# Retention queries and gates as seven products of half-size blocks, in one stretch ahead of the retention heads

## What was changed

Eleven jobs of the feed-forward's kind (`MIX_JOBS`: three for the queries of heads 1 to 3, eight for the gates, two tiles each) are done in one stretch between the values of head 0 and its scores. Their results are staged in two halves of `ret_y`, stored to DRAM by SP, and loaded again by ScalarE's queue when a head needs them; silu is then done in place. The sums of token halves `t2_raw` for them are made from `x2_hi + x2_lo` by VectorE ahead of the rotations of head 0. For room, h and the attention's output go to DRAM and come back before the merge. The head loop has no query and no gate result any more: the output weights of the head before and the keys of the head after take their places.

```diff
@@ results() @@
+    for j in range(2):
+        add(("rk", 0, j), 1)
+    for i in range(3):
+        add(("rv", 0, i), 4 * (i == 2))
+    job_results(add, MIX)
     for hd in range(RET_H):
         if hd:
-            add(("rq", hd, 1), 1)
-        for j in range(2):
-            add(("rk", hd, j), 1)
...
+            for i in range(3):
+                add(("rv", hd, i), 4 * (i == 2))
+            for j in range(WR_EARLY):
+                add(("wr", hd - 1, j), j % 2)
         for kt in range(NQ + 1):
             add(("rs", hd, kt))
-        add(("rg", hd, 1), 1)
+        if hd:
+            for j in range(WR_EARLY, KD):
+                add(("wr", hd - 1, j), j % 2)
+        if hd + 1 < RET_H:
+            for j in range(2):
+                add(("rk", hd + 1, j), 1)
         for d in range(4):
             add(("ry", hd, d))
...
+MIX_JOBS = [("rq", hd) for hd in range(1, RET_H)] + [("rg", hd, p) for hd in range(RET_H) for p in range(2)]
+WR_EARLY = 2
+GR_EARLY = 3
@@ SP @@
                 sp.dma_start(w_raw[j][:], w_dram[b // RING, j]).then_inc(s_raw[j], 16)
+                n, second = divmod(b - FFN_FIRST[MIX], 2)
+                n -= 3
+                if second and 0 <= n < len(MIX_JOBS):
+                    for bank in BANKS:
+                        wait_evac(sp, (bank, MIX, n))
+                    sp.dma_start(kept_dram[:, 2 * n:2 * n + 2, :], staged(n)).then_inc(s_kept[n % 2], 16)
@@ ScalarE @@
+            act.wait_ge(s_yaout, 16 * KD)
+            mixer_jobs()
+            gates_in(0)
+            for hd in range(RET_H):
+                if hd:
+                    w_split(BLOCK["rv", hd, 2] + RING + 1)
+                    values_out(hd)
+                    w_split(BLOCK["rv", hd, 2] + RING + 3)
...
+                if hd + 1 < RET_H:
+                    act.dma_start(dec[:], dec_dram[:, hd + 1]).then_inc(s_dec, 16)
+                    queries_in(hd + 1)
+                    ahead(("rk", hd + 1, 0))
+                    keys_out(hd + 1, 0)
+                    ahead(("rk", hd + 1, 1))
+                    keys_out(hd + 1, 1)
+                    w_split(BLOCK["rk", hd + 1, 1] + RING)
+                    for a in range(2):
+                        rotated_high(hd + 1, a)
...
                 for d in range(4):
                     copy_out(("ry", hd, d), ret_y[:, d, :])
...
+                    nc.scalar.activation(buffer[:], buffer[:], ACT.Silu).then_inc(s_rgs, 1)
...
                 rsqrt(("rn", hd), 1.0 / T, T)
+                x_high(4, 0, M, y_hi)
+                if hd + 1 < RET_H:
+                    gates_in(hd + 1)
@@ VectorE @@
+                dve.wait_ge(s_t2raw, KD // 2)
+                for pair in range(KD // 2):
+                    mix_sums(pair)
+                rotate(0, 0)
+                rotate(0, 1)
+                first_sum(i, 0)
+                second_sums(i, 0)
+                mix_sum_low(0)
+                third_sum(i, 0)
+                for pair in range(1, KD // 2):
+                    mix_sum_low(pair)
+                sum_low(i, 0, "S3")
+                sum_low(i, 0, "S4")
+                dve.wait_ge(s_hout, 16 * KD // 2)
+                values_low(0)
+                dve.wait_ge(s_yaout, 16 * KD)
...
+                if hd:
+                    for j in range(WR_EARLY, KD):
+                        ret_out(hd - 1, j)
+                if hd + 1 < RET_H:
+                    rotate(hd + 1, 0)
+                    rotate(hd + 1, 1)
@@ PE @@
+            keys_of(0)
+            wide([("rv", 0, i) for i in range(3)])
+            for n in range(len(MIX_JOBS)):
+                for name in PRODUCTS:
+                    product(MIX, n, name, T // 2, lambda k: mix_tokens(n, name, k))
             for hd in range(RET_H):
                 if hd:
-                    dense(("rq", hd, 1), SEQ, (x2_hi, x2_lo))
...
+                    wide([("rv", hd, i) for i in range(3)], lambda: total(("rn", hd - 1), 8, T))
+                    for j in range(WR_EARLY):
+                        ret_out(hd - 1, j)
...
-                dense(("rg", hd, 1), SEQ, (x2_hi, x2_lo))
+                if hd:
+                    for j in range(WR_EARLY, KD):
+                        ret_out(hd - 1, j)
+                if hd + 1 < RET_H:
+                    keys_of(hd + 1)
...
-                dense(("rg", hd, 2), SEQ, (x2_hi, x2_lo))
-                total(("rn", hd), 8, T)
-                dense(("rg", hd, 3), SEQ, (x2_hi, x2_lo))
-                dense(("rq", hd + 1, 0) if hd + 1 < RET_H else ("gr", 0), SEQ, (x2_hi, x2_lo))
...
+            dense(("gr", 0), SEQ, (x2_hi, x2_lo))
+            total(("rn", RET_H - 1), 8, T)
+            for j in range(1, GR_EARLY):
+                dense(("gr", j), SEQ, (x2_hi, x2_lo))
```

More of the change, by code:

```diff
@@ L215, in job_at, with kept_at @@
 def job_at(i, n):
-    return (i - 1) * len(JOBS) + n
+    return JOB_START[i] + n
+def kept_at(job):
+    return 2 * MIX_JOBS.index(job)
 def product_at(i, n, name):
@@ L243, in before_job, with job_results @@
     return JOBS[n - 1][1] if JOBS[n - 1][0] == kind else None
+def job_results(add, i):
+    add(("wx", i))
+    add(("wy", i))
+    for n in range(len(JOBS_OF[i])):
+        for bank in BANKS:
+            add((bank, i, n), 2 if bank == "pa" else 0)
 def ffn_results(add, i):
@@ L251, in ffn_results @@
         add(("up", i, f), 1)
-    add(("wx", i))
-    add(("wy", i))
-    for n in range(len(JOBS)):
-        for bank in BANKS:
-            add((bank, i, n), 2 if bank == "pa" else 0)
+    job_results(add, i)
     for d in range(KD):
@@ L531 @@
 BLOCKS_PADDED = -(-BLOCKS // RING) * RING
-FFN_FIRST = {i: BLOCK["pa", i, 0] for i in (1, 2)}
-FFN_BLOCKS = 2 * len(JOBS)
-assert FFN_BLOCKS % RING == 0
+FFN_FIRST = {i: BLOCK["pa", i, 0] for i in JOBS_OF}
+FFN_BLOCKS = {i: 2 * len(jobs) for i, jobs in JOBS_OF.items()}
 def ffn_of(b):
-    return next((i for i, first in FFN_FIRST.items() if first <= b < first + FFN_BLOCKS), None)
+    return next((i for i, first in FFN_FIRST.items() if first <= b < first + FFN_BLOCKS[i]), None)
 def whole(b):
-    return b - sum(FFN_BLOCKS for first in FFN_FIRST.values() if b >= first + FFN_BLOCKS)
+    return b - sum(FFN_BLOCKS[i] for i, first in FFN_FIRST.items() if b >= first + FFN_BLOCKS[i])
 def operand_place(i, n, name):
@@ L550, in operand_place, with last_product @@
     return (FFN_FIRST[i] + o // 2) % RING, slice(o % 2 * 512, o % 2 * 512 + 512)
-def last_product(tile):
-    return max(g for g in range(len(PRODUCTS) * len(JOBS)) if g % (2 * RING) // 2 == tile) + 1
+def last_product(i, tile):
+    return max(g for g in range(len(PRODUCTS) * len(JOBS_OF[i])) if g % (2 * RING) // 2 == tile) + 1
 CONST = {}
@@ L1584, in _ @@
+            for j in range(KD):
+                ahead(("wr", RET_H - 1, j))
+            for j in range(GR_EARLY, KD):
+                ahead(("gr", j))
+                if j == GR_EARLY:
+                    x_high(2, 0, M, merged_hi)
+                sigmoid(j)
                 x_high(1, j - 1, M, merged_hi)
@@ L2394, in _ @@
[L2394 to L2403 removed]
+                x1, x2 = (square[j][:, 0:T] if name == "rq" else rk_raw[:, j, :] for j in range(2))
@@ new lines, in f_and_x @@
+                def f_and_x(n, job, name, k):
+                    if job[0] == "down":
+                        if k == ROUND - 1:
+                            pe.wait_ge(s_flo, f_part(i, ROUND * job[1] + k, f_name.get(name, "T")))
+                        return [a[:, k, part_of[name], 0:half] for a in (fo_hi, fo_lo)]
+                    if name in token_part:
+                        odd, c = token_part[name]
+                        return [a[:, 2 * k + odd, c0 + c * half:c0 + c * half + half] for a in (x_hi, x_lo)]
+                    if n == 0:
+                        pe.wait_ge(s_tlo, (i - 1) * KD // 2 + k + 1)
+                    return [a[:, k, TOKEN_SUMS.index(token_sum[name]), 0:half] for a in (ts_hi, ts_lo)]
@@ L2799, in ffn @@
                 for n, job in enumerate(JOBS):
                     for name in PRODUCTS:
-                        product(n, job, name)
+                        product(i, n, name, half, lambda k: f_and_x(n, job, name, k))
                 b1 = BLOCK[("down", i, 0)]
@@ L3225, in stream @@
                 w.reshape(4, P, KD, P)[:, :, j:j + 2].transpose(1, 2, 0, 3).reshape(P, 1024)))
-    for j in range(1, KD):
+    keys_of(0)
+    wide(part("rv", 0, 512))
+    for job in MIX_JOBS:
+        at = job[1] * 256 if job[0] == "rq" else job[1] * 512 + job[2] * 256
+        for j in range(2):
+            turned(part(job[0], at + j * P, P))
+    for hd in range(RET_H):
+        if hd:
+            wide(part("rv", hd * 512, 512))
+            ret_out(hd - 1)
+        if hd + 1 < RET_H:
+            keys_of(hd + 1)
+    for j in range(GR_EARLY):
+        cols(part("gr", j * P, P))
+    ret_out(RET_H - 1)
+    for j in range(GR_EARLY, KD):
         cols(part("gr", j * P, P))
```

597 lines of the change are left out of this document (380 added, 217 removed).

## The program it belongs to

```python
def second_block(...):
    h = h + 0.5 * swiglu(rmsnorm_2(h, ffn1_norm), gate1, up1, down1)
    h = h + hybrid_mixer(rmsnorm_2(h, mix_norm), pos, k_top, w_in, w_ret_out, w_att_out, w_mix_out)
    h = h + 0.5 * swiglu(rmsnorm_2(h, ffn2_norm), gate2, up2, down2)
    return rmsnorm_2(h, final_norm)[:, N_META:]

def hybrid_mixer(u, ...):
    rq, rk, rv, rg, aq, ak, av, iq, ik, iw, g_ret, g_att = split(u @ w_in)   # retention: 4 heads,
    rq = rope(rq); rk = rope(rk) * 256 ** -0.5                              # keys 256, values 512 wide
    yr = retention(rq, rk, rv)                                              # scores * decay @ values, normalised
    yr = (silu(rg) * yr) @ w_ret_out
    ya = dsa_attention(rope(aq), rope(ak), av, rope(iq), rope(ik), iw, k_top) @ w_att_out
    merged = sigmoid(g_ret) * yr + sigmoid(g_att) * ya
    return merged @ w_mix_out
```

## Baseline

| | us |
|---|---|
| median of 3 runs | 1926.14 (1925.92 to 1926.17) |
| the profiled execution | 1926.5 |
| its span | 1924.2 |
| PE busy | 1905.3 (99%) |
| VectorE, ScalarE, GpSimd busy | 1182.2, 988.1, 1016.6 |
| mean granted clock of PE | 0.998 of full |

### Profiler output for the unedited kernel

One profiled execution on the slowest core, in us unless ns is written; L12 is line 12 of the kernel. 1 busy time (PEld: TensorE's weight loads), 2 busy tenths in 40 slices (PEclk: granted clock), 3 DMA queues, 4 the chain that ended last, 5 costly groups with the idle time before them and its releaser, 6 DMA issues.

```text
span 1924.2 us, 31665 instructions
## 1 busy us (share of the span) xinstructions
PE 1905.3 (99%) x11974; PEld 1677.7 (87%) x11974; DVE 1182.2 (61%) x2140; ACT 988.1 (51%) x1746; POOL 1016.6 (53%) x1100
## 2 busy tenths in 40 slices
PE   9999999999999999999999999999999999999998
PEld 6788777899999998789998888888888789999996
DVE  7845776877777757985442353334334367777765
ACT  5634454667676656434443252333334357767663
POOL 6432212588487475553333444454444568858554
PEclk9999999999999999999999999999999999999999
DMA  5221111222333333222221312232222222323332
GB/s 198 88 66 45 45 34 34 75 90 89 112 108 102 107 121 107 73 96 67 67 66 52 119 55 94 77 98 83 83 77 77 88 99 80 118 89 121 104 106 88
DMA packets 49653, 168.36 MB, mean 87 GB/s; under 512 B 6368, under 2 KB 8544, under 8 KB 49504
## 3 DMA queue, kind: packets, MB, share of 16 engines
q1 hardware_dynamic: 46576, 160.85, 25.1%
q10 hardware_dynamic: 2928, 5.51, 0.8%
HBM read 164.24 MB, written 2.10 MB: 86 GB/s over the span
## 4 chain that ended last, share of the span: by engine, by line
PE 92%; DVE 6%; ACT 1%; issue 1%; DMA 0%; POOL 0%; DVEq 0%; ACTq 0%
PE slot L2502 90%; DVE qkv L1726 1%; DVE x_lo L2266 0%; PE slot L2971 0%; DVE xt L2258 0%; DVE x_lo L1972 0%; PE slot L2687 0%; DVE qkv L1723 0%; DVE xt L2005 0%; PE slot L2652 0%; DVE slot L1720 0%; DMA small<-small_in 0%; DVE square L2023 0%; DVE h L2000 0%; DVE xt L1679 0%
## 5 line engine op out<-in xcount | busy, mean ns | idle before, releaser
L3049 POOL TENSOR_TENSOR w_lo<-w_raw,w_hi 128x256 fp32r<-128x256 f32 x744 | 600.1, 841 | 717.0 <-ACT w_hi L985 709.5
L2502 PE MATMUL slot<-x_hi,w_hi 128*128 128x264 f32 (+2 forms) x1384 | 469.4, 339 | 1.1 <-DVE x_lo L2266 0.7
L2502 PE MATMUL slot<-x_hi,w_lo 128*128 128x264 f32 (+2 forms) x1384 | 456.8, 330 | 0.0
L2502 PE MATMUL slot<-x_lo,w_hi 128*128 128x264 f32 (+2 forms) x1384 | 455.9, 329 | 0.0
L3055 POOL TENSOR_TENSOR w_lo<-w_raw,w_hi 128x512 fp32r<-128x512 f32 x168 | 218.4, 1311 | 151.8 <-ACT w_hi L1060 149.4
L2502 PEld LDWEIGHTS slot<-x_hi,w_hi 128*128 128x128 f32 x1384 | 260.3, 188 | 34.2 <-issue 7.6
L2502 PEld LDWEIGHTS slot<-x_lo,w_hi 128*128 128x128 f32 x1384 | 260.2, 188 | 25.2
L2502 PEld LDWEIGHTS slot<-x_hi,w_lo 128*128 128x128 f32 x1384 | 260.5, 188 | 24.0 <-issue 1.4
L985 ACT ACTIVATE w_hi<-w_raw 128x1024 fp32r<-128x1024 f32 x189 | 197.3, 1052 | 142.9 <-PE slot L2502 135.5
L2046 DVE TENSOR_TENSOR w_lo<-slot,w_hi 128x512 fp32r<-128x512 f32 x224 | 154.0, 688 | 95.2 <-ACT w_hi L1060 88.8
L2502 PE MATMUL slot<-x_sums_hi,w_hi 128*128 128x264 f32 (+1 forms) x640 | 180.7, 282 | 1.2 <-issue 1.2
(11 more groups left out here) (411 smaller groups left out, 4194.4 us busy)
## 6 DMA issues: line engine op xcount, KB each, us to landing
w_raw<-weights SPq DMA_DIRECT2D x301, 512.0 KB, 3.2
h<-x_t ACTq DMA_DIRECT2D x4, 512.0 KB, 6.7
dec<-decays ACTq DMA_DIRECT2D x4, 264.0 KB, 3.1
const<-consts SPq DMA_DIRECT2D x1, 576.0 KB, 6.6
at_rot<-rotations ACTq DMA_DIRECT2D x1, 528.0 KB, 4.1
ix_rot<-rotations ACTq DMA_DIRECT2D x1, 528.0 KB, 5.7
rt_rot<-rotations ACTq DMA_DIRECT2D x1, 528.0 KB, 3.6
w_raw<-weights SPq DMA_DIRECT2D x2, 256.0 KB, 4.3
```

Source lines behind the costliest of these rows:

```text
L2502: return nc.tensor.matmul(out, lhsT, rhs, start=start, stop=stop, skip_group_check=onto)
L3049: nc.gpsimd.tensor_tensor(w_lo[j][:, piece], w_raw[j][:, piece], w_hi[j][:, piece].bitcast(F32), ALU.subtract).then_inc(s_lo, pieces)
```

## Measured

The kernel now needs 0.67% more time.

The changed kernel takes 1939.0 us (median of 4 runs, 1938.3 to 1939.7) against 1926.1 of the kernel before: ratio 1.0067, 95% interval 1.0050 to 1.0085. The forecast was 1931.5 us, its range 1920 to 1939. The sign is right, and the time lies at the very end of the range. The profiled execution took 1939.0 us with a span of 1936.8, against 1924.2 before: 12.6 us to be found.

A forecast was written before the change was run, and what follows sets the result against it. The kernel was taken as bound by PE's stream of matmuls (busy 99%). Terms -14.0 + 11.4 + 4.5 + 0.4 + 3.2 = +5.5 us gave 1932.0 against the profiled execution, 1931.5 us as a median; range 1920 to 1939.

The forecast's parts named there:

- Work: PE's stream: 22 query and gate results removed (123.1 us), 11 jobs of 9.92 us added (109.1); net -14.0 us.
- rival D: Jobs miss the feed-forward pace because a store or load stands in SP's queue; 1937 us, chance 0.04.
- Between keys and values: Before the values of heads 1 to 3, PE waits for ScalarE's copies of `ry`; 3 x 3.8 = +11.4 us.
- Entry: Before the first job's first product, PE waits for VectorE's low part of the values; +4.5 us.
- Exit: After the jobs, the next key block's high part and remainder outlast the scores; +0.4 us.
- What costs nothing: Stores and loads of h, attention output and job outputs, and the last head's normalisation, all taken as covered; no cost.
- Clock: Behind the four new waits the granted clock more likely than not falls; 0.8 us each, +3.2 us.
- Rival C: Within the values, the sum of squares becomes late, 3 us in each of three heads; about 1940 us, chance 0.13.
- Rival A: The waits come without a falling clock; +2.3 us, 1928.4 us, chance 0.20.
- rival B: Cover nearly holds, VectorE and GpSimd not in each other's way; waits 3 x 2.4, 1920.2 us, faster, chance 0.18.

The follow-up runs named there:

- held kernels: Kernel before, PE held ahead of the values of heads 1 to 3 by 1, 2, 3 or by 4, 6, 10 dummy ScalarE copies; 1938.7 and 1955.6 us.
- The one with the sum moved back: The one with all four orders, with only the sum of squares put back behind the first weight block of the values; 1933.0 us.
- The one with all four orders: Changed kernel with entry reordered, head 1's queries loaded early, three output copies before the keys' high part, sum of squares one weight block later; 1915.9 us.
- The best version: The one with all four orders, plus first keys in banks 4 and 5 and ScalarE's first-job queue in the order TensorE asks; 1913.5 us.

## Review

### Why the prediction came out as it did, step by step

- **Work**, -14.0 predicted, -14.4 measured; a job 9.92 against 9.88 us. Right, and rival D with it: no store or load broke the pace.
- **Between keys and values**, 3 x 3.8 predicted. At heads 2 and 3 right to 0.1 us, with the named releaser. Moving the block showed both its parts, 1 us of queue and the contention. At head 1 the step failed: the wait was 6.64 us. The chain was put on a head whose queries came from PE. In the new order they come by a load that stands behind the scores in ScalarE's queue, and the price of that load was worked out nowhere. With the load early GpSimd's backlog behind the jobs still held the wait at 5.36, so taking the chain from an undisturbed head was wrong as well. +2.8 us.
- **Entry**, 4.5 predicted, 3.2 measured, released as said by VectorE's low part of the values. The size was between my ends, 0 and 5.8. What was not seen is that the entry's ScalarE queue holds as much back: with VectorE's part mended, 2.3 us moved to the third product, then to the fifth.
- **Exit**, 0.4 predicted, 0.2 measured.
- **What costs nothing**: the bank of the first keys was missing from that list. It holds the last attention output until VectorE has multiplied it: 0.8 us.
- **Clock**, 3.2 predicted, 7.85 measured. This is the term of the sum that was mis-sized most, 4.6 of the 7.1 us that the sum lacked against the span. The fall came at all four places, as said. Its price was set at 0.8 each, on the argument that part of the slow time falls into the wait. Measured are 1.65 us behind each wait before values and 2.9 in the jobs. The held kernels show that the loss does not shrink when the wait grows, up to 11.62 us, and in the changed kernel the slow level went on well into the work behind it. The row used for it, the end of the kernel, shows a fall but no return.
- **Rival C** was the right mechanism at the wrong moment. The squares were not late in the changed kernel, with 2.3 us to spare, 1.65 of it a gift of the slow clock. Its mechanism, GpSimd's remainders under the squares, came with the block moved: 0.91 us. With the copies first they are late by another, the earlier start of the values: 5.06 and 3.09 us. Rival A (no fall of the clock) and rival B (a cover that nearly holds) are refuted, A by the windows, B by the waits.

The sum of the misses: clock +4.6, head 1 +2.8, first keys +0.8, entry -1.3, exit -0.2, work -0.4, and 0.65 in the attention outputs. That is 7.0 of 7.1 us.

That 1939.0 lies in the range at all is luck in part. The upper end stood there for rival C's near end, a late sum of squares, which did not come in the changed kernel; what filled the range was the clock's price and head 1.

### What to carry to other kernels

A stretch that is saved has to be paid in the order of the queues around it: here 14 us of work were saved and 27 lost, and 25 of these came back by moving groups of instructions and one pair of banks, with no work left out. Look for the copy that frees an accumulator bank and ask what stands ahead of it on its engine, loads and weight splits too; then ask what is late next, since both edits that mended only one wait at the entry found the same 2.3 us two products on. And price a wait in the stream at its length plus a possible fall of the clock, read from a row that shows the return, not only the fall.

### What was not expected of the hardware

The granted clock behind a wait. In the stretch that the change touches, all traces together, it fell behind waits of 1.83, 2.28, 2.33, 2.40, 2.92 and 3.09 us and stayed at 1.00 behind 1.96, 2.27 (twice), 2.92 and 3.09 us. The two waits of 3.09 us are in one kernel, and 2.28 and 2.27 stand at the same product of two. Behind 1.35 us and less it stayed, and behind all 22 waits of 3.2 us or more it fell. The wait some 9 us after the kernel's start, 1.4 to 2.5 us long, was followed by 1.00 in all fourteen traces. So from 1.83 to 3.09 us the length alone does not decide. Where it fell before values, the loss over the first 12 matmuls was 1.5 to 2.0 us whatever the length, up to 11.62. The Trainium skill's page "TensorE: Matmul & The Clock Gate", section "What's actually happening", says that the activity is counted in a window that runs freely and is not tied to the work. That fits equal waits with unequal ends; no run here held the phase fixed to show it. What decides in this band stays open. It may also be why some kernels scatter. The one with the sum moved back, which has three such waits (2.27, 3.09 and 3.09 us), spread over 4.5 us between runs (1930.9 to 1935.5), with a mean granted clock of 0.997 in the shortest run and 0.995 in the three longest. The one with all four orders, which has one (2.27 us), had three runs at 1915.7 to 1915.9 and two at 1917.2. The best version, which has none, spread over 0.4. This fits, but of each kernel one run alone was traced, so it is not shown.
